# A third buffer, moved query norms and split filter tables in the convolution-and-keys loop of an encoder layer

## The edit

Four things are changed. There are three buffers for turned spectra instead of two, the third in the place of z tiles that have been read. The queries' squares, sums, norms and rotations stand in other turns (first group 0 to 3, second 9 to 11) and behind the products and the key scaling of their turn. The keys' mean is a scalar_tensor_tensor with a tensor of 1/96 instead of a tensor_scalar, and one query factor a tensor_tensor instead of a tensor_scalar. The filter blocks, one fp32 matmul each, become three fp32r matmuls of split halves (high by high, high by low, low by high); the halves of the weight and of the hidden table are made on ScalarE and VectorE before the loop, the last piece (two blocks) at the start of it. The key rotation and the first decay move behind these.

```diff
-QUERIES_AT = [2, 5]
+QUERY_SQUARES, QUERY_SUMS, QUERY_NORM, QUERY_ROTATION = [0, 9], [1, 10], [2, 11], [3, 11]
...
-        turned = [at(f"turned{s}", 2 * HW, 57344 + 4096 * s) for s in range(2)]
+        turned = [at(f"turned{s}", 2 * HW, a) for s, a in enumerate((57344, 61440, 90112 + 6 * 4 * HW))]
...
 TensorE, filter_block
-                    pe.wait_ge(w3_in, 48)
-                    pe.wait_ge(hst_ready, 1)
...
-                mm(bank(0), cols(hst, n, P), w3[:, :], start=True, stop=True)
+                pe.wait_ge(w_lo, 2 * CT + high_piece(n)[0] + 2)
+                high = high_piece(n)[1]
+                mm(bank(0), high, w3h[:, :], start=True, stop=False)
+                mm(bank(0), high, w3l[:, :], start=False, stop=False)
+                mm(bank(0), cols(hstl, n, P), w3h[:, :], start=False, stop=True)
...
 ScalarE
+            def table_high(s):
+                if s == 0:
...
+                    fn(w3h[:, :], w3[:, :], ACT.Copy).then_inc(w_hi, 1)
...
+                a, b = PIECES[s]
+                fn(hsth[s][:, :], hst[:, a * P:b * P], ACT.Copy).then_inc(w_hi, 1)
...
-                    if s >= 2:
-                        act.wait_ge(prod_done, 2 * (s - 1))
-                    fn(turned[s % 2][:, 0:HW], bank(2), ACT.Identity, scale=par("sign", 1)).then_inc(b_ev, 1)
+                    if s >= 3:
+                        act.wait_ge(prod_done, 2 * (s - 2))
+                    elif s == 2:
+                        act.wait_ge(z_mm, 2)
+                    fn(turned[s % 3][:, 0:HW], bank(2), ACT.Identity, scale=par("sign", 1)).then_inc(b_ev, 1)
...
+            table_high(0)
+            table_high(1)
             act.wait_ge(kvt_mm, 1)
             fn(kvnT[:, :], ps[:, 0:T], ACT.Identity, scale=par("kv_a")).then_inc(kvt_ev, 1)
-            decay(0)
             skip_rows()
             query_latent_out()
+            decay(0)
+            table_high(2)
             gate_middle()
...
 VectorE
-                ts(k, k, krss[:, t:t + 1], 1.0 / QK, ALU.add, ALU.mult).then_inc(kms_ready, 1)
+                V_.scalar_tensor_tensor(k, k, krss[:, t:t + 1], share[:, :], ALU.add, ALU.mult).then_inc(kms_ready, 1)
...
+            def table_low(s):
+                dve.wait_ge(w_hi, 2 * CT + s + 2)
+                if s == 0:
+                    tt(w3l[:, :], w3[:, :], w3h[:, :].bitcast(F32), ALU.subtract).then_inc(w_lo, 1)
+                a, b = PIECES[s]
+                tt(hstl[:, a * P:b * P], hst[:, a * P:b * P], hsth[s][:, :].bitcast(F32), ALU.subtract).then_inc(w_lo, 1)
...
                 if n < TT:
                     key_sums(n)
-                if n - 1 in QUERIES_AT:
-                    query_sums(QUERIES_AT.index(n - 1))
-                if n - 2 in QUERIES_AT:
-                    query_norm(QUERIES_AT.index(n - 2))
-                if n - 3 in QUERIES_AT:
-                    query_rotation(QUERIES_AT.index(n - 3))
                 if seg_at(n) is not None:
                     products(seg_at(n))
...
                 if n < TT:
                     key_straight(n)
                 if n == 0:
+                    table_low(2)
                     gate_sides()
...
+                if n in QUERY_SUMS:
+                    query_sums(QUERY_SUMS.index(n))
+                if n in QUERY_NORM:
+                    query_norm(QUERY_NORM.index(n))
+                if n in QUERY_ROTATION:
+                    query_rotation(QUERY_ROTATION.index(n))
```

More of the change, by code:

```diff
@@ L132, in build @@
         xsum = at("xsum", TT, 7968)
+        share = at("share", NH, 8064)
         XH = at("XH", KD * T, 8192, F32R)
@@ L157, in build @@
         hst = at("hst", LAGS, 168960)
+        hstl = at("hstl", LAGS, 168960, F32R)
+        hsth = [at(f"hsth{s}", n * P, a, F32R) for s, (n, a) in enumerate(((8, 49152), (2, 167936), (2, R0 + 27648)))]
+        w3l, w3h = at("w3l", HW, 175104, F32R), at("w3h", HW, 79872, F32R)
         fhid = hst[0:64, :]
@@ L207, in build @@
         qsq = at("qsq", NH * QK, R0 + 4096 * 6)
-        qlsq = at("qlsq", 2 * TO, 79872)
+        qlsq = at("qlsq", 2 * TO, R0 + 30720)
         qrope = at("qrope", 2 * NH * ROPE, R0 + 4096 * 7)
@@ L376, in filter_bank, with high_piece @@
             return bank(3 + n if layer else 6 + n % 2)
+        def high_piece(n):
+            s, first = ((0, 0), (1, 8), (2, 10))[(n >= 8) + (n >= 10)]
+            return s, cols(hsth[s], n - first, P)
+        PIECES = [(0, 8), (8, 10), (10, 12)]
         def raw_in(r):
@@ L1151, in decay @@
                 fn(dec[:, :], delta[:, :], ACT.Exp, scale=par("negt", n)).then_inc(dec_ready, 1)
+            def table_high(s):
+                if s == 0:
+                    act.wait_ge(w3_in, 48)
+                    act.wait_ge(hst_ready, 1)
+                    act.wait_ge(kv_mm, TT)
+                    fn(w3h[:, :], w3[:, :], ACT.Copy).then_inc(w_hi, 1)
+                if s == 2:
+                    act.wait_ge(ql_mm, 1)
+                a, b = PIECES[s]
+                fn(hsth[s][:, :], hst[:, a * P:b * P], ACT.Copy).then_inc(w_hi, 1)
             def skip_rows():
@@ L1188, in spectrum_out @@
                     s = LAG_OF.index(n)
-                    if s >= 2:
-                        act.wait_ge(prod_done, 2 * (s - 1))
-                    fn(turned[s % 2][:, 0:HW], bank(2), ACT.Identity, scale=par("sign", 1)).then_inc(b_ev, 1)
-                    fn(turned[s % 2][:, HW:], bank(1), ACT.Identity, scale=par("sign", 0)).then_inc(b_ev, 1)
+                    if s >= 3:
[3 more added lines that the diff above has]
+                    fn(turned[s % 3][:, 0:HW], bank(2), ACT.Identity, scale=par("sign", 1)).then_inc(b_ev, 1)
+                    fn(turned[s % 3][:, HW:], bank(1), ACT.Identity, scale=par("sign", 0)).then_inc(b_ev, 1)
             def key_tile(g, t):
@@ L1335, in _ @@
                     keys_out(n - 2, 1)
-                if n in QUERIES_AT:
-                    query_squares(QUERIES_AT.index(n))
+                if n in QUERY_SQUARES:
+                    query_squares(QUERY_SQUARES.index(n))
                 if n + 1 < NB:
@@ L1437, in _ @@
             G.memset(warm[:, :], 0.0).then_inc(const_ready, 1)
+            G.memset(share[:, :], 1.0 / QK).then_inc(const_ready, 1)
             pool.wait_ge(const_ready, 1)
@@ L1462, in _ @@
                         power(qr[0:rows, s:s + 1], qms[0:rows, s:s + 1], half[0:rows, 0:1], ql_pow)
-                if n - 1 in QUERIES_AT:
-                    s = QUERIES_AT.index(n - 1)
+                if n in QUERY_SUMS:
+                    s = QUERY_SUMS.index(n)
                     rows = (OP, OS)[s]
@@ L1627, in _ @@
             ts(krss[:, :], krss[:, :], QK * EPS, None, ALU.add, ALU.bypass).then_inc(rot_step, 1)
[L1628 to L1639, removed]
             def filter_block(n):
@@ L1656, in key_sums @@
                 dve.wait_ge(k_red, t + 1)
-                ts(k, k, krss[:, t:t + 1], 1.0 / QK, ALU.add, ALU.mult).then_inc(kms_ready, 1)
+                if t == 0:
+                    dve.wait_ge(const_ready, 3)
+                V_.scalar_tensor_tensor(k, k, krss[:, t:t + 1], share[:, :], ALU.add, ALU.mult).then_inc(kms_ready, 1)
             def segment(s):
@@ L1663, in segment @@
                 dve.wait_ge(b_ev, 2 * sum(k <= m for k in LAG_OF))
-                tt(turned[s % 2][:, :], ps[:, BANK:3 * BANK], turned[s % 2][:, :], ALU.add).then_inc(seg_ready, 1)
+                tt(turned[s % 3][:, :], ps[:, BANK:3 * BANK], turned[s % 3][:, :], ALU.add).then_inc(seg_ready, 1)
             def products(s):
@@ L1669, in products @@
                 dve.wait_ge(seg_ready, s + 1)
-                a = turned[s % 2]
+                a = turned[s % 3]
                 z = ps[:, 3 * BANK:5 * BANK].rearrange("p (r c) -> p r c", r=2)
@@ L1687, in key_straight @@
                 tt(heads(kf[t % 2], QK)[:, :, 0:NOPE], heads(bank(5 + t % 2), NOPE), r, ALU.mult).then_inc(kn_done, 1)
+            def table_low(s):
[4 more added lines that the diff above has]
+                tt(hstl[:, a * P:b * P], hst[:, a * P:b * P], hsth[s][:, :].bitcast(F32), ALU.subtract).then_inc(w_lo, 1)
+            table_low(0)
+            table_low(1)
             for b in range(2):
@@ L1708, in _ @@
             tt(brow[32:33, :], fbias[32:33, :], brow[32:33, :].bitcast(F32), ALU.subtract).then_inc(lag_ready, 1)
+            dve.wait_ge(rows_in, 112)
+            dve.wait_ge(ropek_in, 16)
+            kr = kv3[:, :, KVL:]
+            tb, sw, H = heads(ropek, 64), heads(rswap, ROPE), ROPE // 2
+            tt(kr, kr, krw[:, :].unsqueeze(1).broadcast_to([P, TT, ROPE]), ALU.mult).then_inc(rot_step, 1)
+            dve.wait_ge(rot_step, 2)
+            tt(sw[:, :, 0:H], kr[:, :, H:], tb[:, :, ROPE:ROPE + H], ALU.mult).then_inc(rot_step, 1)
+            tt(sw[:, :, H:], kr[:, :, 0:H], tb[:, :, ROPE + H:], ALU.mult).then_inc(rot_step, 1)
+            dve.wait_ge(rot_step, 4)
+            tt(kr, kr, tb[:, :, 0:ROPE], ALU.mult).then_inc(rot_step, 1)
+            dve.wait_ge(rot_step, 5)
```

(3 more changed lines are left out.)

## The program it belongs to

```python
def _hyena_filters(L, ...):
    ...
    h = jnp.sin(freq * (h @ filt_w2 + filt_b2))
    h = h @ filt_w3                       # the filter blocks
    return h[:, :HY_WIDTH] * decay, h[:, HY_WIDTH:] * decay

def _hyena(hy, ...):
    x0, x1, v = jnp.split(_short_conv(hy, conv_w, conv_b), 3, axis=-1)
    z = v * x1
    zf, kf = jnp.fft.rfft(z, n=2 * L, axis=1), jnp.fft.rfft(kern, axis=0)
    y = jnp.fft.irfft(zf * kf[None], n=2 * L, axis=1)[:, :L] + z * filt_bias
    return x0 * y

def _mla(q_lat, kv_lat, k_rope, ...):
    q = (_rmsnorm(q_lat, q_a_norm_w) @ w_q_b).reshape(B, L, N_HEADS, QK_DIM)
    kv = (_rmsnorm(kv_lat, kv_a_norm_w) @ w_kv_b).reshape(B, L, N_HEADS, QK_NOPE + V_DIM)
    k = concat(kv[..., :QK_NOPE], k_rope)          # then q, k = _rmsnorm, rotation, softmax(q k) v
    ...
```

## Where the time went without the edit

| what | before |
|---|---|
| median of 3 runs (lowest to highest) | 492.82 us (492.67 to 494.02) |
| the profiled execution, its span on the slowest core | 493.46 us, 491.6 us |
| PE, DVE, ACT, POOL busy | 97%, 67%, 52%, 23% of the span |
| DVE busy, 220 to 250 us | 9.59, 9.56, 9.63 of each 10 us |
| PE busy, 220 to 250 us | 9.19, 9.57, 8.53 of each 10 us |
| keys' mean (tensor_scalar, 128x8), min/median/max | 231/558/1344 ns |
| norm and rotation of the 32 query rows on DVE, start to next start | 2.10 and 1.33 us |

### Its profile

One profiled execution on the slowest core, in us unless ns is written; L12 is line 12 of the kernel. 1 busy time (PEld: TensorE's weight loads), 2 busy tenths in 40 slices (PEclk: granted clock), 3 DMA queues, 4 the chain that ended last, 5 costly groups with the idle time before them and its releaser, 6 DMA issues. The chain is left out here.

```text
span 491.6 us, 7402 instructions; the slowest of 8 cores (487.8 to 491.6 us)
## 1 busy us (share of the span) xinstructions
PE 477.7 (97%) x2938; PEld 405.2 (82%) x2938; DVE 331.9 (67%) x416; ACT 255.8 (52%) x439; POOL 111.8 (23%) x80
## 2 busy tenths in 40 slices
PE   8999999999999999999899999999999999999996
PEld 5688687888899965544445999999999999999996
DVE  1570489746335165999995566666999986676766
ACT  3596544422123566877775122255676665555554
POOL 0000140000000142788896410033222222000000
PEclk9899999999999999999999999999999999999999
DMA  7999811202023200000002900309887897878701
GB/s 174 315 306 279 246 47 44 97 1 85 1 85 130 92 0 2 0 1 1 1 0 78 327 39 1 129 1 321 283 255 221 272 295 260 275 246 260 239 31 53
DMA packets 19414, 67.53 MB, mean 137 GB/s; under 512 B 2610, under 2 KB 3731, under 8 KB 19124
## 3 DMA queue, kind: packets, MB, share of 16 engines
q1 hardware_dynamic: 19380, 67.06, 43.6%
HBM read 66.40 MB, written 0.66 MB: 136 GB/s over the span
## 5 line engine op out<-in xcount | busy, mean ns | idle before, releaser
L1495 DVE TENSOR_TENSOR wsl<-ring,wsh 128x1024 fp32r<-128x1024 f32 x69 | 90.7, 1337 | 22.6 <-ACT wsh L1254 22.4
L1254 ACT ACTIVATE wsh<-ring 128x1024 fp32r<-128x1024 f32 x69 | 72.8, 1057 | 36.7 <-PE ps L934 36.7
L933 PE MATMUL ps<-xwp,wsh 128*128 128x320 f32 x256 | 66.4, 347 | 0.0
L933 PE MATMUL ps<-hidp,wsh 128*128 128x320 f32 x256 | 66.1, 346 | 0.0
L934 PE MATMUL ps<-xwp,wsl 128*128 128x160 f32 x256 | 60.4, 236 | 0.0
L934 PE MATMUL ps<-hidp,wsl 128*128 128x160 f32 x256 | 60.4, 236 | 0.0
L565 PE MATMUL ps<-XH,wh 128*128 128x512 f32 (+1 forms) x192 | 50.4, 371 | 1.5 <-DVE uraw L1495 0.8
L1418 POOL TENSOR_TENSOR Y<-Y,prod 128x512 f32<-128x512 f32 (+1 forms) x30 | 48.7, 1638 | 11.4 <-DVE prod L1495 9.6
L934 PEld LDWEIGHTS ps<-xwp,wsl 128*128 128x128 f32 x256 | 48.9, 191 | 0.0
L934 PEld LDWEIGHTS ps<-hidp,wsl 128*128 128x128 f32 x256 | 48.9, 191 | 0.0
L565 PE MATMUL ps<-XL,wh 128*128 128x512 f32 (+1 forms) x192 | 48.4, 361 | 0.0
(11 more groups left out here) (246 smaller groups left out, 948.2 us busy)
## 6 DMA issues: line engine op xcount, KB each, us to landing
ring<-ring SPq DMA_DIRECT2D x81, 512.0 KB, 5.2
xraw<-xT SPq DMA_DIRECT2D x8, 640.0 KB, 11.8
xtok<-xtok SPq DMA_DIRECT2D x10, 512.0 KB, 7.4
ring<-wz SPq DMA_DIRECT2D x8, 512.0 KB, 9.8
early<-ring SPq DMA_DIRECT2D x3, 512.0 KB, 4.5
wql<-wql SPq DMA_DIRECT2D x1, 1024.0 KB, 4.9
plew<-plew SPq DMA_DIRECT2D x1, 1024.0 KB, 13.6
fmask<-mask SPq DMA_DIRECT2D x2, 384.0 KB, 12.4
```

Of the source, the lines that this page charges most:

```text
L933: mm(out, cols(wsh[i % SPLIT], k, P), moving, start=k0 + k == 0, stop=k0 + k == last)
L1254: fn(wsh[i % SPLIT][:, :], raw_tile(r)[:, :], ACT.Copy).then_inc(ws_hi, 1)
L1495: return V_.tensor_tensor(out, a, b, op)
```

## Measured

Change in run time: +2.1%.

The changed kernel took 503.67 us (median; 503.02 at the lowest) against 492.75 us: a ratio of 1.0212, 95% interval 1.0187 to 1.0237. It is slower by about 10.5 us. One of its four runs took 531.11 us with two cores at a lower granted clock; the ratio is of the other three.

The account below looks back on a forecast made before the run. TensorE was taken to set the pace in the loop of thirteen turns. Stalls -4.0, filter blocks -1.9, splits +0.2 and the end +3.7 summed to -2.0 us, so 490.8 us, range 487.9 to 493.6.

Parts of the forecast that it names:

- The end of the loop: Query transposes after turn 11: TensorE would wait until about 269.9 for the second group's norm and rotation, 3.7 us lost.
- The stalls inside the loop: Seven turns up to 253.68: 4.45 us of TensorE stalls, of which some 4.0 us were expected back.
- The queries' new turns in the middle: Loop: query work leaves turns 3 to 8 for 1 to 3 and 10 to 11, within the 4.0 us gain.
- The filter blocks: Twelve blocks on TensorE: three fp32r products take about 0.70 us instead of one fp32 product's 0.86; 1.9 us gained.
- all the splits: Splits of the tables, where ScalarE waited for TensorE and in the key rotation's place on VectorE: 0.2 us added.
- The keys' mean: Loop: up to 1.34 us as a tensor_scalar, should be short again, 0.23 us undisturbed; within the 4.0 us gain.
- The strongest way to the other side: VectorE and GpSimd keep pacing the loop, 1 us of stalls returns, tail's 3.7 us stands: 495.5 us; slower, chance 0.17.

## Review

### Why the prediction was wrong

The prediction was 490.8 us, within 487.9 to 493.6, so a gain; the kernel took 503.67 against 492.75, a ratio of 1.0212 (1.0187 to 1.0237). The main cause is the place of the second query group (32 rows): its norm and rotation now stand behind the products of turn 11 on VectorE, and TensorE's query transposes at the loop's end have to wait for them. With only that group put back to its old turns the ratio fell to 1.0017 (0.9990 to 1.0043). On TensorE's timeline the stretch from the last block spectra to the first scores grew from 5.00 to 15.04 us. Two steps of the prediction failed: the price of this end, and the gain inside the loop.

**The end of the loop: seen, but priced at 3.7 us instead of 10.0.** The prediction named this wait and its order, and took the 3.43 us that the group's norm and rotation had in their old place. Two things were missing in that price.

First, in the new place the work runs beside GpSimd's additions of the products into Y, which begin with the very products that the work was put behind. There it takes 6.66 us: the 32x768 multiplication by the norm weight 1.90 us instead of 0.95, the 32x8 one 1.46 instead of 0.14. With GpSimd's additions held until the queries were rotated, the same instructions took 3.44 us, TensorE waited 3.72 us instead of 6.94, which is the prediction's own figure, and the ratio fell to 1.0138 (1.0120 to 1.0156). A duration read in one place is good only for the company that it had there. The trace shows the two engines taking turns: the 32x8 multiplication ended at 267.52 us, right behind the first addition (265.15 to 267.49), and the multiplication after it, which began before the next addition, kept its 0.95 us. The multiplications of the filter blocks by their decay, with one input in PSUM, take 0.67 to 0.69 us in either company. The Trainium skill ("SBUF — State Buffer", section "Who interferes with whom") says that a VectorE instruction with two SBUF inputs contends with a GpSimd instruction that reads SBUF, and one with at most one SBUF input, outside the two-port modes, does not. By that rule the query multiplications can be hit and the filter blocks' are not; the trace agrees, with 1.90 against 0.95 us for the one by the norm weight and 0.67 to 0.69 us for the filter blocks.

Second, TensorE's granted clock fell to 0.50 (1.2 GHz) during the wait, and the transposes, the spectrum of z and the first scores behind it ran at it: 6.22 us from the transposes to the scores instead of 3.28. With the wait filled by seven useless matmuls the clock stayed at 1.00, this stretch took 3.32 us, and the ratio fell from 1.0212 to 1.0128 (1.0112 to 1.0144). The Trainium skill ("TensorE: Matmul & The Clock Gate", section "What's actually happening") puts it so: "the default state is throttled, and activity releases the throttle". The run with the wait filled agrees, with 1.00 against 0.50. So a wait of TensorE can have two prices, its length and what runs slowly behind it; here the transposes began 7.1 us later behind the spectra, and the stretch behind them took 2.9 us more.

**The stalls inside the loop: 4.0 us were to come back, none did.** This step failed outright: the seven turns took 53.8 us on six cores and 55.4 on the two slowest, against 53.9 to 54.1 before, though the filter blocks alone were to take 1.1 us from them. The prediction took ScalarE's 10.9 us of waits for a turned buffer (it holds a block's turned spectrum until VectorE's products have read it) as the cause of TensorE's stalls. They were a symptom: VectorE had almost no idle time in those turns (9.6 of each 10 us busy from 220 to 250 us before the change). With a third buffer and the queries in their old turns, ScalarE no longer waited for VectorE, but TensorE waited for VectorE's products itself, 4.1 us instead of 1.6 with two buffers, and turns 5 to 9 took 40.1 instead of 39.6 us. The buffer lies over z tiles, so its first use also has to wait until TensorE has read them, a wait that the prediction left out: 3.9 us for ScalarE, and turn 3 took 9.60 instead of 6.91 us. With the queries in their old turns, the kernel was at a ratio of 1.0087 with three buffers and 0.9986 with two. In the changed kernel itself the same wait is there (4.61 us for ScalarE, 2.47 for TensorE in turn 3). With two buffers under the new query turns that wait was gone, but TensorE waited 2.18 us for VectorE at the start of the next turn, so there the buffer's price seems hidden behind the first query group (128 rows); the times of that kernel spread too widely to settle it.

**The queries' new turns in the middle: expected to relieve, they shifted the stall.** The query work of turns 3 to 8 was put elsewhere, and turns 6 to 8 did run at the undisturbed pace of 6.91 us. But the first group's norm and rotation, now in turns 2 and 3, ran beside the additions as well (1.90 us for one multiplication of 0.96, 1.37 and 1.40 us for two of 0.42), and TensorE waited up to 2.46 us for VectorE at the start of turn 5. On a core whose clock stayed up, turns 3 and 4 together grew by 4.9 us, by this and the third buffer, and turns 5 to 9 shrank by 5.1. On the two slowest cores the clock fell behind the wait in turn 5, which took 8.5 us instead of 7.0.

**The filter blocks: right in size, worth less.** Three fp32r products take 0.16 us less than one fp32 product, as predicted: a turn without waits went from 7.07 to 6.91 us. With only the filter blocks and the keys' mean left of the change, next to the order ahead of the loop, the ratio was 0.9986 (0.9964 to 1.0009), and TensorE's stretch from the latents to the first scores 95.35 instead of 96.49 us: 1.1 us, not 1.9. The turns that VectorE paces kept their length (7.66 and 7.74 us against 7.68 and 7.73), so only the others got shorter. Turn 1 grew, from 4.49 to 4.98 us: TensorE waits 0.5 us there for VectorE, which now also makes the last piece of the split tables (0.41 us) in it. The prediction had 0.2 us for all the splits; no run takes them out alone.

**The keys' mean: no gain shown.** The prediction took it that the new form would be short again, at 0.23 us. With the queries and the buffers as before it took 0.72 us at the median of its ten times and 1.36 at most; the old form took 0.56 and 1.34.

**The strongest way to the other side** was forecast as 495.5 us, with VectorE and GpSimd pacing the loop and the end's 3.7 us standing. It came closer, but its loop held only in part: turns 6 to 8 were not paced by VectorE, while the turns before them lost as much as these gained. The price of the end, 10.0 us instead of 3.7, is most of the 8 us by which the kernel lies above even that.

### What to carry to other kernels

Before work is moved behind another instruction, look at what that instruction starts on other engines: a VectorE instruction with two SBUF inputs that took 0.95 us alone took 1.90 beside GpSimd's additions. Work in front of the instruction that the critical engine waits for costs its length in its new company and, as here, the low clock of TensorE behind the wait. Before a buffer is added for an engine that waits, look whether the engine that frees it has idle time, and what must be read first in the place of the new one: here VectorE was busy 9.6 of each 10 us, the wait moved from ScalarE to TensorE, and the new buffer had a wait of its own.

### What the hardware showed that was not expected

Filling the wait at the loop's end with seven useless matmuls gave time back: 0.84%, by a granted clock of 1.00 instead of 0.50 behind it, with the transposes starting as late as without them. With GpSimd's additions held back, the clock was 0.50 behind a wait of 3.72 us too.

The shorter waits inside the loop had different effects on different cores of the changed kernel. On the two slowest cores the block spectrum behind the wait of 2.44 us in turn 5 ran partly slow; on four others it was the one of turn 4, behind the wait of 2.47 us (1.91 us instead of 1.02); two cores went through both waits with every spectrum at 1.02 to 1.10 us. Why the clock fell on one core and not on the other behind equal waits was not settled. Where it fell did matter: the slow spectrum of turn 4 cost nothing that shows, as TensorE then waited less for VectorE (0.8 us instead of 2.4), and the one of turn 5 cost 1.5 us.
